# Three token norms by narrow products, 24 attention heads in one run, a constant load two chunks later

### What is the reference?

```python
def rmsnorm(x, g):
    y = x * lax.rsqrt(jnp.mean(x * x, axis=-1, keepdims=True) + 1e-6)
    return y * g

# first block, layer l
hl = rmsnorm(xl, norm1_g) * (1 + sc1) + sh1        # norm n1
hc = rmsnorm(xc, norm1_g) * (1 + csc1) + csh1
...                                                # hl @ w_in, 12 latent heads over 512 or banded keys,
...                                                # in layer 0 also 12 context heads over 256 keys
xl = xl + g1 * (jnp.concatenate([a_l, b_l, cv_l], -1) @ w_o)
xl = xl + g2 * ec_ffn(rmsnorm(xl, norm2_g) * (1 + sc2) + sh2, ...)   # norm n2, router, 16 experts
```

### What does the change do?

Three norms (n2 of layers 0 and 1, n1 of layer 1) are summed with the squares as the stationary operand and one column of ones, so that the sums lie one per token on partitions; root and reciprocal work on 128x4 (128x2 in layer 1's n2) and the result is spread over 128x128 blocks and turned to rows by a product with the identity. GpSimd no longer takes part in these three. Latent and context heads of layer 0 form one list of 24. The first gain and shift moves into ScalarE's part of the start, before the join. The preparation of the double norm (`both_norms_vector`) moves behind the gather. The constants of the second block are issued two chunks later, and are awaited after the first four chunks of its mixers instead of before the block.

```diff
+        def token_mean_tensor(pe, T, tag):
+            b = take(pe, "mean", tag)
+            PE.matmul(b[:, 0:T // P], ident, no_sums[:, 0:T // P], start=True, stop=False)
+            for k in range(KD):
+                pe.wait_ge(*scalar.at("squares", tag, k))
+                for j in range(T // P):
+                    last = PE.matmul(b[:, j:j + 1], squared(T, tag, k)[:, j * P:(j + 1) * P], ones[:, 0:1],
+                                     start=False, stop=k == KD - 1 and j == T // P - 1)
+            last.then_inc(*tensor.mark("mean", tag))
+        def token_rows_tensor(pe, T, tag):
+            b = take(pe, "unit_rows", tag)
+            for j in range(T // P):
+                pe.wait_ge(*vector.at("token_root", tag, j))
+                last = mm(b[:, j * P:(j + 1) * P], rstd[:, j * P:(j + 1) * P], ident, 0, 1)
+            last.then_inc(*tensor.mark("unit_rows", tag))
+        def token_root_scalar(act, T, tag):
+            out_scalar(act, token_root[:, 0:T // P], bank("mean", tag)[:, 0:T // P], "mean", tag, func=ACT.Sqrt, scale=1.0 / D, bias=eps)
+        def token_unit_vector(dve, T, tag):
+            dve.wait_ge(*scalar.at("mean", tag))
+            link(dve, V.reciprocal(token_root[:, 0:T // P], token_root[:, 0:T // P]))
+            for j in range(T // P):
+                V.tensor_scalar(rstd[:, j * P:(j + 1) * P], ones, token_root[:, j:j + 1], None, ALU.mult).then_inc(*vector.mark("token_root", tag, j))
+            dve.wait_ge(*tensor.at("unit_rows", tag))
+            for k in range(KD):
+                V.tensor_tensor(h[:, k, 0:T], x[:, k, 0:T], bank("unit_rows", tag)[:, 0:T], ALU.mult).then_inc(*vector.mark("unit", tag, k))
...
# start_scalar, at its end (taken out of hybrid_scalar, behind the join "start")
+            act.wait_ge(*vector.at("modulation", 0))
+            modulate_scalar(act, T2, ("n1", 0), *modulation(0, 0))
...
# hybrid_tensor, likewise on the other engines
-            attend_tensor(pe, head_list(l, 0), prob1, probT1, ("lat", l), ada(0))
-            join(tensor, pe, ("lat_done", l))
-            if l < L - 1:
-                attend_tensor(pe, head_list(l, 1), prob1, probT1, ("ctx", l), ada(1))
-                join(tensor, pe, ("ctx_done", l))
+            attend_tensor(pe, all_heads(l), prob1, probT1, ("heads", l), ada)
+            join(tensor, pe, ("heads_done", l))
...
-            mean_tensor(pe, TQ, ("n2", l))
-            keep_busy(pe, 5 if l < L - 1 else 3)
+            token_mean_tensor(pe, TQ, ("n2", l))
             join(tensor, pe, ("mixed", l))
...
# moe_tensor, first lines
+            keep_busy(pe, 2)
+            token_rows_tensor(pe, T, ("n2", l))
+            keep_busy(pe, 1)
...
-                mean_tensor(pe, NS * S, after_moe(l))
-                keep_busy(pe, 5)
+                token_mean_tensor(pe, NS * S, after_moe(l))
             join(tensor, pe, ("moe", l))
+            if l < L - 1:
+                keep_busy(pe, 2)
+                token_rows_tensor(pe, NS * S, after_moe(l))
+                keep_busy(pe, 1)
...
# moe_vector
-                both_norms_vector(dve)
...
             dve.wait_ge(*vector.now("sel"))
+            if NS == 1:
+                both_norms_vector(dve)
             for e in range(NE):
                 expert_vector(dve, l, e)
...
# mixer_tensor, likewise on VectorE; taken out of the program before the join "block1"
             join(tensor, pe, ("mixers", l))
+            pe.wait_ge(second_loaded, 16 * (len(second_list) + len(third_list)))
...
-                join(tensor, pe, "start")
+                tensor.close("start")
...
-                    if n == last_expert[L - 1]:
+                    if n == last_expert[L - 1] + 2:
                         wait_used(max(m for m in range(n + 1) if home[m] == CONST_SLOT))
                         for dst, src in third_list:
                             sp.dma_start(dst, src).then_inc(second_loaded, 16)
```

More of the change, by code:

```diff
@@ L351, in program, with ada_slot, all_heads @@
         ADA_CUT = (ADA_FIRST, 6)
[L352 to L357, removed]
+        ADA_AT = ((7, 9, 11, 14, 17, 20), (1, 3, 5, 7, 9, 11))
+        def ada_slot(l, i):
+            return ADA_AT[l].index(i) + l * ADA_CUT[1] if i in ADA_AT[l] else None
+        def all_heads(l):
+            return head_list(l, 0) + (head_list(l, 1) if l < L - 1 else [])
         def ada_after(l, c):
@@ L437, in program @@
         xtok = arena[:, 8192:8192 + 4096].rearrange("p (s j d) -> p s j d", s=2, j=2)
-        sink_row = stat[0:1, 128:152]
+        sink_row = stat[0:1, 128:140]
         TURNS = ((0, P), (1, rows - P), (2, 16))
@@ L581, in on_pool @@
         def on_pool(tag):
-            return 4 if tag == ("n1", 1) else KD - 1
+            return KD - 1
         def sum_pool(pool, T, tag):
@@ L601, in mean_tensor @@
             mm(b[:, 0:T], ones, squared(T, tag, 0), n, n + 1).then_inc(*tensor.mark("mean", tag))
+        token_scale, no_sums = stat[:, 106:108], stat[:, 148:152]
+        token_root = stat[:, 144:148]
+        def token_mean_tensor(pe, T, tag):
[23 more added lines that the diff above has]
+                V.tensor_tensor(h[:, k, 0:T], x[:, k, 0:T], bank("unit_rows", tag)[:, 0:T], ALU.mult).then_inc(*vector.mark("unit", tag, k))
+            book.new[("vector", "unit_rows", tag)] = vector.n["normed"]
         def root_scalar(act, T, tag):
@@ L930, in hybrid_tensor, with ada @@
             join(tensor, pe, ("heads", l))
[L931 to L938, removed]
-            rotating[0] = 7
-            attend_tensor(pe, head_list(l, 0), prob1, probT1, ("lat", l), ada(0))
-            join(tensor, pe, ("lat_done", l))
-            if l < L - 1:
-                attend_tensor(pe, head_list(l, 1), prob1, probT1, ("ctx", l), ada(1))
-                join(tensor, pe, ("ctx_done", l))
+            def ada(i):
+                if ada_slot(l, i - 1) is not None:
+                    ada_tensor(pe, 1, ada_slot(l, i - 1))
+                if ada_slot(l, i) is not None:
+                    rows_tensor(pe, 1, ada_slot(l, i))
+            rotating[0] = 7
+            attend_tensor(pe, all_heads(l), prob1, probT1, ("heads", l), ada)
+            join(tensor, pe, ("heads_done", l))
             rotating[0] = 8
@@ L963, in hybrid_vector @@
                 modulation_vector(dve, l, "norm1_g", 8)
-                unit_vector(dve, T2, ("n1", l))
+                token_unit_vector(dve, T2, ("n1", l))
             lists = in_list(l)
@@ L1025, in hybrid_vector @@
             join(vector, dve, ("heads", l))
[L1026 to L1033, removed]
+            attend_vector(dve, all_heads(l), prob1, probT1, ("heads", l),
+                          lambda i: ada_vector(dve, 1, ada_slot(l, i - 1)) if ada_slot(l, i - 1) is not None else None)
+            join(vector, dve, ("heads_done", l))
             for d in range(KD):
@@ L1044, in hybrid_scalar @@
             if l:
[L1045 to L1048, removed]
+                token_root_scalar(act, T2, ("n1", l))
+                modulate_scalar(act, T2, ("n1", l), *modulation(l, 0))
             for c, chunk in enumerate(in_list(l)):
@@ L1071, in hybrid_scalar @@
             join(scalar, act, ("heads", l))
-            def ada(s):
-                return lambda i: rows_scalar(act, 1, ada_slot(l, s, i)) if ada_slot(l, s, i) is not None else None
-            attend_scalar(act, head_list(l, 0), prob1, probT1, ("lat", l), ada(0))
             SC.activation(mix[:, 6:8, 0:TQ], cv[:, :, 0:TQ], ACT.Copy).then_inc(*scalar.mark("chain"))
[L1077 to L1080, removed]
+            attend_scalar(act, all_heads(l), prob1, probT1, ("heads", l),
+                          lambda i: rows_scalar(act, 1, ada_slot(l, i)) if ada_slot(l, i) is not None else None)
+            join(scalar, act, ("heads_done", l))
             for d in range(KD):
@@ L1314, in moe_vector @@
                 V.memset(aff, 0.0).then_inc(*vector.mark("chain"))
-                both_norms_vector(dve)
             modulation_vector(dve, l, "norm2_g", 32)
-            unit_vector(dve, NS * S, ("n2", l))
+            token_unit_vector(dve, NS * S, ("n2", l))
             out_vector(dve, logits[:, 0:NS * S], bank("router", l)[0:NE, 0:NS * S], "router", l)
@@ L1362, in moe_scalar @@
             NS = 2 if l < L - 1 else 1
-            root_scalar(act, NS * S, ("n2", l))
+            token_root_scalar(act, NS * S, ("n2", l))
             modulate_scalar(act, NS * S, ("n2", l), *modulation(l, 24))
@@ L2206, in mixer_vector @@
             join(vector, dve, ("mixers", l))
+            dve.wait_ge(second_loaded, 16 * (len(second_list) + len(third_list)))
             together(stick_vector(dve, l), moba_vector(dve, l))
@@ L2295, in ffn_tensor @@
                 pe.wait_ge(*vector.at("no_sums"))
-                PE.matmul(sums[:, 0:2], ident, no_sums, start=True, stop=False)
+                PE.matmul(sums[:, 0:2], ident, no_sums[:, 0:2], start=True, stop=False)
             def turn_out(d):
@@ L2353, in program @@
```

(6 more changed lines are left out.)

### What does the profiler show before the change?

The page is one execution under the profiler, slowest core; times in us unless marked ns, Lnnn a source line. Parts: engine busy times, 40 slices in busy tenths (PEclk is TensorE's granted clock), DMA queues, the critical chain, the costliest instruction groups (busy, mean ns, idle before and its releaser), DMA issues.

```text
span 2374.0 us, 26811 instructions
## 1 busy us (share of the span) xinstructions
PE 2202.6 (93%) x11479; PEld 1607.2 (68%) x11479; DVE 733.7 (31%) x1532; ACT 448.6 (19%) x964; POOL 86.8 (4%) x82
## 2 busy tenths in 40 slices
PE   6998898998899989987998989999999899999998
PEld 3444445655565466544877878888887688888887
DVE  2127613132325731212355424200015544141001
ACT  3004413111111421001133112100003321210000
POOL 1000010000000010000001100000000011000000
PEclk9999989999999999999999999999999999999999
DMA  9560502999922448998522314443644231234353
GB/s 369 207 221 2 195 18 106 375 425 426 412 84 72 142 195 354 427 426 360 186 83 95 107 36 142 142 161 115 165 144 142 71 107 57 106 138 161 125 140 91
DMA packets 172903, 435.00 MB, mean 183 GB/s; under 512 B 6218, under 2 KB 64498, under 8 KB 156146
## 3 DMA queue, kind: packets, MB, share of 16 engines
q1 hardware_dynamic: 171648, 430.90, 48.5%
q10 hardware_dynamic: 1138, 2.39, 0.3%
HBM read 432.23 MB, written 1.05 MB: 183 GB/s over the span
## 4 chain that ended last, share of the span: by engine, by line
PE 79%; DMA 9%; DVE 7%; ACT 3%; issue 1%; POOL 0%; ACTq 0%; DVEq 0%; SPq 0%; POOLq 0%
PE bank L274 75%; DMA ring<-in_exp_w_up 4%; DMA cst<-in_exp_w_up 1%; PE bank L735 1%; PE bank L526 1%; DMA ring<-in_exp_w_gate 1%; DMA ring<-in_exp_w_down 1%; DMA arena<-in_exp_w_up 1%; DMA ring<-in_w_in 1%; DMA arena<-in_x 1%; DVE arena L700 1%; DVE rstd L618 0%; ACT h L613 0%; DVE bank L715 0%; ACT arena L705 0%
## 5 line engine op out<-in xcount | busy, mean ns | idle before, releaser
L274 PE MATMUL bank<-h,ring 128*128 128x256 f32 (+2 forms) x3888 | 936.0, 401 | 22.2 <-DMA ring<-in_w_in 8.7
L274 PEld LDWEIGHTS bank<-h,ring 128*128 128x128 f32 (+1 forms) x3888 | 738.4, 191 | 204.7 <-issue 103.5
L274 PE MATMUL bank<-arena 128*64 128x256 f32 (+12 forms) x1856 | 327.5, 375 | 52.5 <-ACT arena L705 12.9
L274 PEld LDWEIGHTS bank<-arena 128*128 128x128 f32 (+5 forms) x1856 | 224.4, 191 | 140.7 <-issue 75.5
L274 PE MATMUL bank<-arena,ring 128*128 128x256 f32 x1216 | 267.3, 382 | 5.8 <-DVE arena L2223 3.9
L274 PEld LDWEIGHTS bank<-arena,ring 128*128 128x128 f32 x1216 | 231.5, 191 | 39.0 <-DVE arena L2223 4.7
L705 ACT ACTIVATE arena<-bank 128x256 f32<-128x256 f32 (+5 forms) x263 | 116.2, 460 | 603.3 <-PE bank L274 577.7
L274 PE MATMUL bank<-ring,arena 128*64 128x256 f32 x1376 | 156.1, 381 | 20.7 <-DMA ring<-in_exp_w_up 14.3
L274 PEld LDWEIGHTS bank<-ring,arena 128*64 128x64 f32 x1376 | 99.6, 137 | 83.6 <-DMA ring<-in_exp_w_up 20.2
L700 DVE COPY arena<-bank 128x256 f32<-128x256 f32 (+7 forms) x114 | 60.9, 536 | 298.0 <-PE bank L274 245.3
L592 POOL TENSOR_TENSOR arena<-arena 128x256 f32<-128x256 f32 (+1 forms) x45 | 41.2, 915 | 1588.1 <-ACT arena L579 1312.9
(11 more groups left out here) (302 smaller groups left out, 1585.8 us busy)
## 6 DMA issues: line engine op xcount, KB each, us to landing
ring<-in_w_in SPq DMA_DIRECT2D x31, 2048.0 KB, 7.9
ring<-in_exp_w_gate SPq DMA_DIRECT2D x22, 2048.0 KB, 14.8
ring<-in_exp_w_up SPq DMA_DIRECT2D x21, 2048.0 KB, 15.7
ring<-in_exp_w_down SPq DMA_DIRECT2D x20, 2048.0 KB, 16.0
ring<-in_ada_w SPq DMA_DIRECT2D x18, 2048.0 KB, 10.3
ring<-in_w_ffn_down SPq DMA_DIRECT2D x16, 1408.0 KB, 6.9
ring<-in_w_ffn_gate SPq DMA_DIRECT2D x10, 2048.0 KB, 7.9
ring<-in_w_ffn_up SPq DMA_DIRECT2D x10, 2048.0 KB, 7.8
```

Of the source, the lines that this page charges most:

```text
L274: return PE.matmul(o, lhsT, rhs, start=(k == 0), stop=(k == n - 1))
```

### How long did it take before?

| what | before |
|---|---|
| median of 3 runs | 2381.19 us (2378.74 to 2381.38) |
| profiled execution: own time / span | 2375.79 us / 2374.0 us |
| TensorE busy | 2202.6 us (93%) |
| VectorE, ScalarE, GpSimd busy | 733.7, 448.6, 86.8 us |
| chain that ended last | PE 79%, DMA 9%, DVE 7%, ACT 3%, issue 1% |
| mean granted TensorE clock | 0.982 |

### Faster or slower?

New time over old: 0.9961, so close to no change.

The changed kernel takes 2369.11 us (median of 13 runs, 2366.27 to 2371.94), the kernel before 2378.74 us in the same sessions (13 runs, 2372.51 to 2381.38). The ratio is 0.9961, 95% interval 0.9954 to 0.9968: faster by 0.4%, 9.6 us between the medians, where 27 us were forecast.

What follows compares the result with a forecast made beforehand. TensorE was taken to bound most of the kernel, DMA both expert stages. Terms 4.5 + 5.5 + 4.7 + 3 + 4.2 + 8.5 = 30.4 us, less 3 us held back, gave 2381 - 27 = 2354 us, range 2347 to 2363.

Steps and rivals of the forecast that it cites:

- Start: Block start: ScalarE's gain and shift begins at 40.59 us behind the join, though tile 0 is ready about 35.7; 4.5 us go.
- Attention as one run of 24 heads: Between latent and context heads: one list of 24 avoids idles from emptying and refilling the pipeline, saving about 5.5 us.
- Norm n2 of layer 0: Reciprocal, wide root and wide ones product shrink, against 1.5 us for spreading and turning; router starts about 4.7 us sooner.
- Norm n1 of layer 1: Same reciprocal shrinks, but 32 narrow products follow squares already waiting; 3 us gained.
- Norm n2 of layer 1: Double norm's preparation ahead of it goes, but the new spreading seemed held until GpSimd's fill ended; 4.2 us gained.
- Early weights for the second block: Second block's start: first w_in chunk issued ahead of the constants should be there; 8.5 of 8.75 us TensorE idle saved.
- Time won ahead of the DMA-bound expert stages: Both expert stages: TensorE's progress releases their DMA starts, so time won ahead of them should carry through.
- The way to the other side: Fewer fillers drop the clock at each norm, early chunks delay last expert's weights; 5 us lost, 2386 us; slower 0.02.

### Why was the prediction wrong?

The forecast was 2354 us (2347 to 2363), faster by 27; the kernel took 2369.11 us, faster by 9.6. Main cause: the narrow token sums, products with the squares as the stationary operand and one column of ones. With the three norms put back to the wide form and all else of the change kept, the kernel took 2355.73 us; with the three narrow norms alone in the kernel before it took 2393.08 us against 2380.17. The narrow form costs 13.8 us of span in the changed kernel (2367.3 against 2353.5). The forecast had booked 11.9 us as a gain at these three norms, 4.2 of it at n2 of layer 1, where VectorE's preparation of a later norm moved out of the way as well. Without the narrow form the change won 24.4 us (2355.73 against 2380.17), where the forecast's other terms add up to 22.7; that they agree is partly luck, as attention gave more than forecast and the second block less.

The step that failed is this one: "the 3.35 us reciprocal, the wide root and the wide ones product shrink, against about 1.5 us for spreading and turning". It counted the sums among what shrinks and priced the new ones behind the last output product at nothing. In the trace they are 32 products in line on TensorE, 9.16 us, where the wait for the last square and two products of 512 columns had stood, 3.7 us from the projection's end (366.84 to 370.5). The forecast saw the 32 products for layer 1's n1 and still took 3 us of gain there.

The 13.8 us have two parts:

- The clock, 8.5 us, by the run with the same number of products at 64 columns each: 2358.8 us of span against 2367.3. That run also pays for the added columns, so the clock's part is rather more: at 0.103 us a record (an fp32 product is two records in the trace), 64 one-column records would take 6.6 us at the full clock, by estimate, and the 64-column ones took 7.25. With one column the granted clock fell from 2.4 to 1.2 GHz within the sums (1.00 in the first 3.2 us, 0.50 in the last 2.9 us), although TensorE was busy in 9.09 of 9.10 us; with 64 columns it stayed at 1.00. With 64 columns the sums took 1.9 us less, and the fillers and turning products behind them, as many in both kernels, ran at the full clock and not at half of it (1.99 us instead of 3.78, 1.13 instead of 1.92). The page "TensorE: Matmul & The Clock Gate" of the Trainium skill (Loop structure matters more than you think) gives back-to-back matmuls as the form that keeps the engine warm; the trace differs for one-column products.
- The other 5.3 us are what the narrow form costs over the wide one with the clock at 1.00: about 1.8 us at n2 of layer 0, 1.3 at n1 of layer 1, 2.4 at n2 of layer 1. Most of it is put down to the number of products, 7.25 us of them for a norm over 512 tokens, less what the short root and reciprocal save; no run isolates this. About 1.2 us of the third norm's share is another thing, by estimate from the trace: two spreading operations took 1.81 us there behind GpSimd's fill, and 0.28 us each elsewhere. The products do not hide: spread over the output projection they took 0.2 us each there. The kernel then took 2368.55 us, no better, as the clock still fell (0.53 in layer 0's fillers, 0.50 over the sums left behind layer 1's last scatter product). With GpSimd adding squares first, so that 8, 20 and 4 products were left for 32, 32 and 16, the kernel took 2354.92 us. The clock fell behind eight products too (0.50 while the result was turned), so its gain is from both parts. Fewer products of 64 columns each is a form that no run tried.

The same page of the Trainium skill (LDWEIGHTS) puts a 128-column load at its columns over 1.2 GHz, by estimate 0.107 us. The pace of one-column records, each with its own load, is close to that at the full clock (31 in 3.20 us, 0.103 us each) and twice it at the lower one (14 in 2.89 us, 0.207 us).

Point by point, with what the two traces show:

- Start, forecast 4.5 us, measured 4.3 (first product on h from 41.83 to 37.51 us). Right. Of the lead, 1.3 us was lost again ahead of the first scores, where the same stretch of TensorE work took 22.04 us at a granted clock of 0.86 instead of 20.76 at 0.92.
- Attention as one run of 24 heads, 5.5 us, measured 7.8 (lead of 3.5 us at the first scores, 11.4 at the output projection). The direction was right and the term too small; no run separates the joined list from the copy that moved out of the gap.
- Norm n2 of layer 0, forecast 4.7 us shorter, measured 5.5 us longer (11.2 to 16.7 us from the output projection's end to the router). Wrong, as above.
- Norm n1 of layer 1, forecast 3 us shorter, measured about 6 us longer (the lead went from 5.8 to -0.1 us). Wrong, as above.
- Norm n2 of layer 1, forecast 4.2 us, measured 3.1 up to the gather (lead from -0.6 to 2.5). The forecast took it that the preparation of a later norm, done by VectorE ahead of this one, was held by a fill of GpSimd, and that the new spreading would be held too. That was right: two spreading operations took 1.81 us, 0.28 us each is usual, and the fill ended at 867.12 us, they at 867.27. The Trainium skill's page "GPSIMD Engine Reference" (Key points) says that GpSimd shares its SBUF interfaces with VectorE and contends with VectorE's instructions in a 2-port mode or with two SBUF inputs. The trace agrees in that a tensor-scalar was held; which mode it ran in, no run shows. More than half of what was won is in the router, 3.95 us instead of 5.83, at a granted clock of 1.00 instead of 0.61. From the projection's end to the router it took 10.6 us before, 9.5 with the narrow form, and 7.2 with the wide form and the preparation moved away: the gain came from moving the preparation.
- Early weights for the second block, forecast 8.5 us, measured 4.9 (lead from 1.9 to 6.8 us; idle 8.75 to 3.85 us). The transfer did leave the path; the term was too large because the next wait was not looked for. TensorE joins the other engines at the end of the expert layer, and they end with the last square at 1122.99 us.
- Time won ahead of the DMA-bound expert stages was to carry through them. It did, but for 0.6 to 0.8 us each (lead from 6.6 to 5.8 us in layer 0, from 2.5 to 1.9 in layer 1).
- The way to the other side that the prediction named, a clock falling at each norm, is what happened at two of three norms. It was put down to fewer fillers, though. With the same few fillers and sums of 64 columns the clock stayed at 1.00, so the sums made the difference. Leaving out four more fillers in each norm gave 2369.94 us, no change in total: 3.3 us were won up to the end of layer 1's output projection and lost again, 2.2 of them by the gather, as the clock then fell at the third norm too.

### What carries over to other kernels?

Price a product by its stationary load as well as its columns. Swapping operands to get a one-column result turned 2 products of 512 columns into 32 of one, 1.95 us into 9.16, and the 3.35 us of the reciprocal do not pay for that. Add the tiles on another engine first, so that few such products are left (here that made the narrow form as good as the wide one, 2354.92 us against 2355.73, and not better beyond the noise). Read the granted clock of the stretch, not the busy share, to see whether TensorE keeps its speed. When a wait is taken away, name the wait that stands right behind it before booking the idle time.

### What did the runs show of the hardware?

While TensorE ran 32 products of one column without a gap (busy 9.09 of 9.10 us), the granted clock fell from 2.4 to 1.2 GHz; with 64 columns each it stayed at 2.4 GHz over 7.2 us, and they were done 1.9 us sooner. The pace of such products follows the granted clock: a one-column record (two make one fp32 product) took 0.103 us at 1.00 and 0.207 us at 0.50. And VectorE's tensor-scalar was held until a GpSimd fill ended: 3.26 us for 128x8 elements, 0.17 us where no fill ran.
